# The second layer's weights in transfers of two pieces

## The diff under test

From the second layer on, pieces NP + 2p and NP + 2p + 1 come in one transfer of 128 rows x 16 KB (2 MB), out of a new DRAM tensor in which they lie side by side, into two neighbouring buffers, with one semaphore increment for both. The last pair is still sent as its six parts. The ring of 19 places becomes one of 9 pairs (18 places); buffer 6 of `raw` isn't used by the second layer. A pair's transfer waits until both of its buffers are free. The first layer's transfers are as they were.

```diff
-LATE_ORDER = (1, 5, 2, 6, 3, 7, 0, 4, 8, 9)
+PAIRS = (7, 0, 2, 4, RAW + 2, RAW + 6, RAW + 0, RAW + 4, RAW + 8)
...
-            at = (n - NP) % RING
-            return (NP - EARLY + at) % RAW if at < RAW else RAW + LATE_ORDER[at - RAW]
+            return PAIRS[(n - NP) // 2 % len(PAIRS)] + (n - NP) % 2
...
+        def second_of_pair(n):
+
+            return NP <= n < LAST - 1 and (n - NP) % 2 == 1
+
+        def comes_with(n):
+            return n - 1 if second_of_pair(n) else n
+
         def landed(n):
-            return 16 * sum(buffer_of(i) == buffer_of(n) for i in range(n + 1))
+
+            return 16 * sum(not second_of_pair(i) and buffer_of(i) == buffer_of(comes_with(n)) for i in range(n + 1))
...
+            for pair in range(NP // 2):
+                n = NP + 2 * pair
+                first = PAIRS[pair % len(PAIRS)]
+                if pair >= len(PAIRS):
+                    sp.wait_ge(piece_done, n + 1 - 2 * len(PAIRS) + 1)
+                elif first < RAW:
+                    user = max(m for m in range(GU0, NP) if buffer_of(m) in (first, first + 1))
+                    sp.wait_ge(lo_dve, split_count(user))
+                    sp.wait_ge(lo_pool, split_count(user))
+                else:
+                    at = first - RAW
+                    user = NP - 1 if at >= EARLY else max(m for m in range(GU0, NP) if place(m) in (at % SPLIT, (at + 1) % SPLIT))
                     sp.wait_ge(piece_done, user + 1)
+                if n < LAST - 1:
+                    both = raw[:, first:first + 2, :] if first < RAW else late[:, first - RAW:first - RAW + 2, :]
+                    sp.dma_start(both.rearrange("p i n -> p (i n)"), w_pairs[pair]).then_inc(loaded[first], 16)
                 else:
-                    sp.wait_ge(piece_done, n - RING + 1)
...
+                    for i in range(2):
+                        source = w_pairs[pair][:, i * PIECE:(i + 1) * PIECE]
+                        for part, signal in zip(piece_parts(n + i), [loaded[buffer_of(n + i)]] + part_loaded[n + i]):
+                            sp.dma_start(piece(n + i)[:, part], source[:, part]).then_inc(signal, 16)
...
-                    pe.wait_ge(loaded[buffer_of(n)], landed(n))
+                    pe.wait_ge(loaded[buffer_of(comes_with(n))], landed(n))
```

More of the change, by code:

```diff
@@ L115, in absent_keys, with build @@
     return np.tile(np.array([[NEG if core - g <= 0 else 0 for g in range(2)]], np.float32), (P, 1))
-def build(nc, xT_in, w_in, w_o, w_gu, w_dn, tabs_in, pool_w, edges_in, out):
+def build(nc, xT_in, w_in, w_o, w_gu, w_dn, w_pairs, tabs_in, pool_w, edges_in, out):
     ctx = ExitStack()
@@ L358, in _ @@
         def _(sp):
[L359 to L362, removed]
+            sources = [w_in[i] for i in range(N_KVP + N_P2 + N_Q)] + [w_o[i] for i in range(N_O)]
+            sources += [w_gu[i] for i in range(N_GU)] + [w_dn[i] for i in range(N_DN)]
             sp.dma_start(x_home[:, :], xT_in).then_inc(xT_loaded, 16)
@@ L373, in _ @@
                     sp.wait_ge(piece_done, 1)
-                elif n < NP + RAW:
+                else:
                     sp.wait_ge(lo_dve, split_count(n - RAW))
                     sp.wait_ge(lo_pool, split_count(n - RAW))
-                elif n < NP + RING:
-                    i = LATE_ORDER[n - NP - RAW]
-                    user = NP - 1 if i >= EARLY else max(m for m in range(GU0, NP) if place(m) == i % SPLIT)
+                sp.dma_start(piece(n), source).then_inc(loaded[buffer_of(n)], 16)
+            for pair in range(NP // 2):
[7 more added lines that the diff above has]
+                    sp.wait_ge(lo_pool, split_count(user))
+                else:
+                    at = first - RAW
+                    user = NP - 1 if at >= EARLY else max(m for m in range(GU0, NP) if place(m) in (at % SPLIT, (at + 1) % SPLIT))
                     sp.wait_ge(piece_done, user + 1)
-                else:
-                    sp.wait_ge(piece_done, n - RING + 1)
-                for part, signal in zip(piece_parts(n), [loaded[buffer_of(n)]] + part_loaded.get(n, [])):
-                    sp.dma_start(piece(n)[:, part], source[:, part]).then_inc(signal, 16)
+                if n < LAST - 1:
+                    both = raw[:, first:first + 2, :] if first < RAW else late[:, first - RAW:first - RAW + 2, :]
+                    sp.dma_start(both.rearrange("p i n -> p (i n)"), w_pairs[pair]).then_inc(loaded[first], 16)
+                else:
+                    for i in range(2):
+                        source = w_pairs[pair][:, i * PIECE:(i + 1) * PIECE]
+                        for part, signal in zip(piece_parts(n + i), [loaded[buffer_of(n + i)]] + part_loaded[n + i]):
+                            sp.dma_start(piece(n + i)[:, part], source[:, part]).then_inc(signal, 16)
             sp.wait_ge(y_first_ready, 1)
@@ L1144 @@
     w_dn_pieces = np.stack([row_pairs(w_dn[0]), row_pairs_by_quarters(w_dn[1])])
+    second = np.concatenate([w_in_pieces[1], w_o_pieces[1], w_gu_pieces[1], w_dn_pieces[1]])
+    w_pairs = np.ascontiguousarray(second.reshape(NP // 2, 2, P, PIECE).transpose(0, 2, 1, 3)).reshape(NP // 2, P, 2 * PIECE)
     def transposed(tokens):
@@ L1159 @@
     shared = {
-        "w_in": w_in_pieces, "w_o": w_o_pieces, "w_gu": w_gu_pieces, "w_dn": w_dn_pieces,
+        "w_in": w_in_pieces[0], "w_o": w_o_pieces[0], "w_gu": w_gu_pieces[0], "w_dn": w_dn_pieces[0], "w_pairs": w_pairs,
         "pool_w": np.ascontiguousarray(inputs["pool_w"].transpose(2, 0, 1, 3)),
@@ L1173 @@
         maps.append({"in_" + name: a for name, a in {**own_inputs, **shared}.items()})
-    order = ["xT", "w_in", "w_o", "w_gu", "w_dn", "tabs", "pool_w", "edges"]
+    order = ["xT", "w_in", "w_o", "w_gu", "w_dn", "w_pairs", "tabs", "pool_w", "edges"]
     nc = _bacc.Bacc("TRN2", target_bir_lowering=False, num_devices=CORES)
```

## The computation

```python
for l in range(DEPTH):                        # DEPTH = 2
    h = _rmsnorm(x, norm_mix[l])
    z = h @ w_in[l]                           # q | k | v | pool channels
    a = _window_sink_attention(q, k, v, attn_sink[l], bias)
    m = _multiscale_pool(p, pool_w[l], pool_scale[l])
    x = x + jnp.concatenate([a, m], axis=-1) @ w_o[l]
    h = _rmsnorm(x, norm_ffn[l])
    x = x + (jax.nn.silu(h @ w_gate[l]) * (h @ w_up[l])) @ w_down[l]
return _rmsnorm(x, norm_final)
```

## The kernel as it stood

| | |
|---|---|
| time, median of 3 runs | 282.96 us (281.49 to 283.73) |
| the profiled execution: its own time | 280.88 us |
| the profiled execution: its span | 278.9 us (cores 277.1 to 278.9) |
| TensorE busy | 248.3 us, 89% |
| VectorE, ScalarE, GpSimd busy | 47%, 40%, 38% |
| mean granted TensorE clock of the cores | 0.990 to 1.000 |

### Profiler output for the unedited kernel

How to read it: one execution, slowest core, us unless ns; L and a number is a source line. 1 busy time by engine, 2 the same in 40 slices (tenths; PEclk the granted TensorE clock), 3 DMA queues, 4 the chain that set the end, 5 groups by cost and what they waited for, 6 DMA issues and landing times.

```text
span 278.9 us, 3377 instructions; the slowest of 8 cores (277.1 to 278.9 us)
## 1 busy us (share of the span) xinstructions
PE 248.3 (89%) x1340; PEld 161.1 (58%) x1340; DVE 131.5 (47%) x157; ACT 112.9 (40%) x165; POOL 105.7 (38%) x60
## 2 busy tenths in 40 slices
PE   0799998996999999999899999987999997866983
PEld 0534566444888888887777746632665664433442
DVE  0609107449599999999499841131122112100001
ACT  2301308476978878784895020253212101020002
POOL 2009300445699999999499900000000000000000
PEclk9999999999999999999999999999999999999998
DMA  6999999999989999999999999999999999999971
GB/s 158 317 335 329 348 336 352 328 349 341 331 301 327 334 350 337 332 348 342 344 317 305 344 341 349 343 337 328 342 354 336 336 342 328 337 332 352 335 276 38
DMA packets 13328, 90.03 MB, mean 323 GB/s; under 512 B 1504, under 2 KB 1664, under 8 KB 2816
## 3 DMA queue, kind: packets, MB, share of 16 engines
q1 hardware_dynamic: 13040, 89.53, 95.2%
q10 hardware_dynamic: 272, 0.28, 0.4%
HBM read 89.54 MB, written 0.26 MB: 322 GB/s over the span
## 4 chain that ended last, share of the span: by engine, by line
PE 58%; DVE 21%; DMA 15%; ACT 4%; issue 1%; ACTq 0%
DVE w_lo L595 15%; PE banks L826 14%; DMA raw<-in_w_dn 12%; PE banks L863 10%; PE banks L806 7%; PE banks L834 5%; PE banks L818 4%; DMA tabs<-in_tabs 3%; PE banks L885 3%; PE banks L854 2%; PE banks L810 2%; ACT w_hi L400 2%; PE banks L895 2%; DVE work L733 2%; DVE work L731 1%; PE banks L907 1%
## 5 line engine op out<-in xcount | busy, mean ns | idle before, releaser
L588 POOL TENSOR_TENSOR w_lo<-raw,w_hi 128x640 fp32r<-128x640 f32 x33 | 95.1, 2915 | 35.7 <-ACT w_hi L400 35.7
L595 DVE TENSOR_TENSOR w_lo<-raw,w_hi 128x1408 fp32r<-128x1408 f32 x33 | 77.2, 2370 | 11.7 <-ACT w_hi L400 11.5
L400 ACT ACTIVATE w_hi<-raw 128x2048 fp32r<-128x2048 f32 x33 | 62.7, 1915 | 9.3 <-PE banks L834 5.1
L826 PE MATMUL banks<-late,x_own 128*64 128x256 f32 x208 | 24.2, 383 | 3.2 <-DMA late<-in_w_gu 2.4
L834 PE MATMUL banks<-w_hi,x_hi 128*128 128x512 f32 x88 | 24.6, 401 | 0.9 <-ACT x_hi L464 0.9
L834 PE MATMUL banks<-w_hi,x_lo 128*128 128x512 f32 x88 | 23.6, 390 | 0.0
L834 PE MATMUL banks<-w_lo,x_hi 128*128 128x512 f32 x88 | 23.6, 390 | 0.0
L826 PEld LDWEIGHTS banks<-late,x_own 128*64 128x64 f32 x208 | 14.2, 137 | 11.2 <-DMA late<-in_w_gu 3.4
L771 DVE SCALAR_TENSOR_TENSOR work<-banks,rstd,work 128x128 f32<-128x128 f32 x11 | 3.9, 350 | 35.6 <-ACT work L522 35.6
L826 PE MATMUL banks<-raw,x_own 128*64 128x256 f32 x176 | 20.5, 383 | 0.0
L834 PEld LDWEIGHTS banks<-w_hi,x_lo 128*128 128x128 f32 x88 | 16.5, 188 | 3.6
(11 more groups left out here) (188 smaller groups left out, 283.6 us busy)
## 6 DMA issues: line engine op xcount, KB each, us to landing
raw<-in_w_gu SPq DMA_DIRECT2D x31, 1024.0 KB, 9.7
raw<-in_w_dn SPq DMA_DIRECT2D x13, 1024.0 KB, 9.8
late<-in_w_gu SPq DMA_DIRECT2D x13, 1024.0 KB, 26.2
late<-in_w_dn SPq DMA_DIRECT2D x7, 1024.0 KB, 34.1
raw<-in_w_in SPq DMA_DIRECT2D x6, 1024.0 KB, 7.9
late<-in_w_in SPq DMA_DIRECT2D x4, 1024.0 KB, 11.9
late<-in_w_o SPq DMA_DIRECT2D x4, 1024.0 KB, 9.9
raw<-in_w_o SPq DMA_DIRECT2D x4, 1024.0 KB, 8.6
```

The source lines that it names most:

```text
L400: a.activation(w_hi[:, place(n), :], piece(n), ACT.Copy).then_inc(hi_ready, 1)
L588: g_.tensor_tensor(w_lo[:, place(n), LO_DVE:], piece(n)[:, LO_DVE:], w_hi[:, place(n), LO_DVE:].bitcast(F32), ALU.subtract).then_inc(lo_po ...
L595: v.tensor_tensor(w_lo[:, place(n), 0:LO_DVE], piece(n)[:, 0:LO_DVE], w_hi[:, place(n), 0:LO_DVE].bitcast(F32), ALU.subtract).then_inc(lo_ ...
L826: mm = pe.matmul(into[h * CH:(h + 1) * CH, 0:HALF], x_own[:, k0 + k, 0:CH], piece(n)[:, k * BANK + h * HALF:k * BANK + (h + 1) * HALF], st ...
```

## A guess before measuring

The prediction took the kernel to be bound by its weight stream where the change acts. +3.0 us at the end against -0.6 to -1.2 us from fewer packets, waits free, gave about +2 us: 284.9 us, range 280.5 to 287.8.

## Timing with the edit

The edit cost 2.3% of the run time.

| | before | after |
|---|---|---|
| time, median | 282.96 us | 288.80 us |
| range | 281.49 to 283.73 | 288.12 to 290.05 |
| ratio | 1 | 1.0229, 95% interval 1.0201 to 1.0258 |
| profiled execution: its time, and span by core | 280.88 us; 277.1 to 278.9 us | 290.05 us; 281.5 to 288.1 us |
| packets | 13328 | 10448 |

Some executions, whatever the kernel, fall into a slower state in which the cores of one die show a lower granted clock (one of the five after did, with 302.88 us); they are left out of the ranges, the ratios and the profiles. The kernel became 2.3% slower by the ratio, and 5.8 us (2.1%) between the medians; 284.9 us was forecast, with a range up to 287.8 us.

The account below looks back on a forecast made before the run.

Parts of the forecast that it names:

- The weight stream bounds the second layer: Where the change acts: DMA engines full at 322 to 344 GB/s; from 236 us on TensorE waits for pieces as they land.
- The last pair adds a piece and a warm-up, 1.95 + 1.05 = 3.0 us: At the end: `w_down`'s piece 7 runs only after piece 8 has landed, with a warm-up behind it, +3.0 us.
- Fewer packets speed up the stream by half a per cent to one: Over the 117 us in which the pairs flow, half the packets make the stream cheaper: -0.6 to -1.2 us.
- The changed waits cost nothing, since the first pairs go out up to one piece later while two are under way: At the first pairs: sent up to one piece later, but some two pieces are under way, so no cost.
- The sum: Whole kernel: the later end against the faster stream, about +2 us, giving 284.9 us.
- The other side: Whole stream: 16 KB packets save 4 to 5%, landing 5 us earlier, net -2 to -3 us, 280 us; faster by over 1%: 0.15.

## Review

### Why the prediction was wrong

The main cause of the 5.8 us is two delays, both of the coarser unit of two pieces and neither of the packets: a hole in the weight stream as the pairs begin (0.97 MB or 2.9 us of the stream; sending those pieces singly again gave back 1.5 to 2.3 us), and one more piece with its warm-up behind the last landing that counts (2.9 us on core 7; sending the last pieces singly gave back 2.9 to 3.7 us). Sending the first eight and four of the last pieces singly again, with 14 pairs left in the middle, brought the time from 1.020 to 1.023 of the kernel before down to 1.003.

- *The weight stream bounds the second layer.* Right: from 172 to 265 us the DMA engines' busy share is 1.00 on the mean of the cores, before and after, and TensorE waits for pieces or pairs on every core near the end. By the Trainium skill's page "DMA: Bandwidth & Descriptors" (section Bandwidth) a core gets about 358 GB/s when both cores of an HBM domain stream; by that rule the rate has little room. The cores' 336 to 344 GB/s outside the hole agree with it, but no run left a neighbour idle, so that it is the HBM that binds isn't shown.
- *The last pair adds a piece and a warm-up, 1.95 + 1.05 = 3.0 us.* Right in kind and size: on core 7 the way from the last landing to the last matmul grew from 6.60 to 9.54 us, and sending pieces 5 to 8 of `w_down` singly took 1.0 to 1.3% off the time, 2.9 to 3.7 us. On five of the eight cores, though, the last wait over 0.2 us was for the pair before: TensorE has only 0.2 to 0.4 us of slack in a pair, and on three of these cores the first piece behind that wait took 3.41 to 3.59 us instead of 1.95.
- *Fewer packets speed up the stream by half a per cent to one.* Not shown: from 195 to 265 us the cores' mean rose from 337.0 to 340.6 GB/s, 1.1%, but the waits had changed too. With pairs read in rows of 8 KB it was 0.3 to 0.7% below that of the kernels with 16 KB rows on its chip, which is within the 0.6% by which the same kernels differ where they move the same transfers. The largest of these figures is 0.7 us of those 70 us.
- *The changed waits cost nothing, since the first pairs go out up to one piece later while two are under way.* This is the step that failed. It set the delay too small and didn't look at how fast buffers come free where the pairs begin. There the first layer's splits pause for 3.8 us, as `w_down` begins. The first transfer of the second layer moved to the far side of the pause: it went out 6.6 us later, about two pieces of the stream, and 9.4 us behind the transfer ahead of it, about as long as a piece takes to land (10.3 us). After it the pairs went out only every 5.8 us. The stream fell from 335.9 to 308.9 GB/s over 36 us. With the first eight pieces sent singly it was 334.9 GB/s, and the time stood at 1.015 of before.
- *The sum.* +3.0 - 1 gave +2; with +2.9 for the hole it is about +5, and 5.8 were measured between the medians (6.5 by the ratio). The rest, 0.9 to 1.6 us, is of the size of the 0.34% (interval 0.11 to 0.57%), about 1 us, that stayed with both ends repaired. What it is stays open, but the traces point to a term that the sum lacked, the lower clock behind the longer waits: with both ends repaired two pieces that take 3.67 us took 5.10 to 5.36 us on five of the eight cores, with no wait behind them to take it up. No run held the clock in that kernel. In the changed kernel itself extra matmuls in the waits held it at 1.00 on the slowest core from 234 to 267 us, and the time was the same within the intervals (ratios 1.0207 and 1.0202, each known to 0.3%).
- *The other side* (16 KB packets save 4 to 5%) didn't come; the measured rise in rate is 1.1% at most.

### What to carry to other kernels

When transfers are merged, look at the two ends of the stretch and not at its mean: what the first merged transfer waits for (the last of several buffers, and any pause of whoever frees them), and what work is left behind the last one. Compare the gap between two issues there with the time from issue to landing of one transfer: here the gap was 9.4 us against 10.3 us, and the DMA engines' share fell to 0.65. In this stream, whose DMA engines were already full, merging in the middle alone gained nothing: the time was 0.3% longer (ratio 1.0034). Look also at the longer waits that a coarser unit makes, and whether the pieces behind them ran at the lower clock.

### What the runs showed of the hardware

- Packets of 16 KB moved the same bytes 0.3 to 1.1% faster than packets of 8 KB, with 8 cores streaming at 334 to 341 GB/s each; differences of 0.6% also stand between stretches with the same transfers, so that no gain is shown.
- Behind waits of 2.46 and 2.74 us for a pair a piece took 3.59 and 3.37 us instead of 1.95, not far from the 3.9 us (twice 1.95, an estimate) of a piece wholly at 1.2 GHz, the lower of the clock's two levels; behind others of 2.35 and 2.84 us it took 1.95 us. On the changed kernel's slowest core the granted clock from 234 to 250 us was 0.82, and with extra matmuls in the waits it was 1.00. The Trainium skill's page "TensorE: Matmul & The Clock Gate" (section Part 1: The HAM clock gate) tells of the clock being gated by how busy the engine is, and the trace agrees. In the changed kernel the time was the same with and without these falls (ratios 1.0202 and 1.0207, each known to 0.3%).
